# A hybrid layer with 32 experts: TensorE's program for experts 2 to 31 as a loop of ten turns of three experts

## What was changed

TensorE's program for experts 2 to 31 is a loop of ten turns with the code of three experts in it; experts 0 and 1 stay in front of it. The loop's counter goes into the values of the waits for weights and into the addresses of the table reads; the turn before an expert's first block is read from the table again, where it was kept from the expert before.

```diff
--- before.py
+++ after.py
@@ -1187,16 +1187,19 @@
             pe.wait_ge(*L.at("dve", "selb1"))
             L.stage("moe")
 
-            def weights(n, expert):
-
-                return places[(PIECES * expert + n) % PLACES].rearrange("p (k n) -> p k n", k=4)
-
-            def landed(n, expert):
-
-                load = PIECES * expert + n
-                return sems(f"in_place{load % PLACES}"), 16 * (load // PLACES + 1)
-
-            def block_of_rows(turn, expert, start=False):
+            def place_of(n, first):
+
+                return (PIECES * first + n) % PLACES
+
+            def weights(n, first):
+
+                return places[place_of(n, first)].rearrange("p (k n) -> p k n", k=4)
+
+            def landed(n, first, group):
+
+                return sems(f"in_place{place_of(n, first)}"), group * (2 * 16) + 16 * ((PIECES * first + n) // PLACES + 1)
+
+            def block_of_rows(turn, first, group, start=False):
                 L.begin_turn(turn)
 
                 pe.wait_ge(*L.at("act", "GT", back=1))
@@ -1208,8 +1211,8 @@
                            start=True, stop=False)
                 for h_ in range(2):
                     for m in range(2):
-                        w = weights(2 * h_ + m, expert)
-                        pe.wait_ge(*landed(2 * h_ + m, expert))
+                        w = weights(2 * h_ + m, first)
+                        pe.wait_ge(*landed(2 * h_ + m, first, group))
                         for k in range(4 * h_, 4 * h_ + 4):
                             for c_ in range(2):
                                 last = mm(ps[m][64 * c_:64 * c_ + 64, :], xcT[:, k, :], w[:, k % 4, 512 * c_:512 * c_ + 512],
@@ -1236,8 +1239,8 @@
                     mm(ps[2][64 * c_:64 * c_ + 64, :], selb[0:96, :], bias[0:96, 2, 512 * c_:512 * c_ + 512], start=True, stop=False)
                 pe.wait_ge(*L.at("act", "hidT"))
                 for h_ in range(2):
-                    w = weights(4 + h_, expert)
-                    pe.wait_ge(*landed(4 + h_, expert))
+                    w = weights(4 + h_, first)
+                    pe.wait_ge(*landed(4 + h_, first, group))
                     for k in range(4 * h_, 4 * h_ + 4):
                         for c_ in range(2):
                             last = mm(ps[2][64 * c_:64 * c_ + 64, :], hidT[:, k % 4, 64 * (k // 4):64 * (k // 4) + 64],
@@ -1247,26 +1250,30 @@
 
             def last_turn_of(expert):
 
-                return pe.value_load(intab[0:1, BLOCKS + expert:BLOCKS + expert + 1], min_val=1, max_val=BLOCKS - 1)
-
-            def further_blocks(before, last, expert):
+                return pe.value_load(intab[0:1, bass.ds(expert + BLOCKS, 1)], min_val=1, max_val=BLOCKS - 1)
+
+            def further_blocks(before, last, first, group):
 
                 with pe.If(last > before + 1):
                     with pe.Fori(2, SEQ // SLOT + 1) as k:
                         with pe.If(last > before + (k - 1)):
-                            block_of_rows(before + k, expert)
+                            block_of_rows(before + k, first, group)
                 L.turn = None
 
             pe.wait_ge(*L.at("in", "b_part", 9))
-            block_of_rows(1, 0, start=True)
+            block_of_rows(1, 0, 0, start=True)
             L.turn = None
             pe.wait_ge(*L.at("dve", "table"))
             last = last_turn_of(0)
-            further_blocks(0, last, 0)
-            for expert in range(1, E_N):
-                before, last = last, last_turn_of(expert)
-                block_of_rows(before + 1, expert)
-                further_blocks(before, last, expert)
+            further_blocks(0, last, 0, 0)
+            before, last = last, last_turn_of(1)
+            block_of_rows(before + 1, 1, 0)
+            further_blocks(before, last, 1, 0)
+            with pe.Fori(0, GROUPS) as g:
+                for n in range(PHASES):
+                    before, last = last_turn_of(g * PHASES + n + 1), last_turn_of(g * PHASES + n + 2)
+                    block_of_rows(before + 1, n + 2, g)
+                    further_blocks(before, last, n + 2, g)
             n_more = pe.value_load(intab[0:1, 80:81], min_val=0, max_val=MAX_MORE)
 
             L.turn = n_more + E_N + 1
```

## What the kernel has to compute

```python
logits = t @ w_router + b_router
top_v, top_e = lax.top_k(logits, TOP_K)            # 4 of 32 experts for each of 256 tokens
gates = jax.nn.softmax(top_v, axis=-1)
...
a = jnp.minimum(xb @ w_gate[e] + b_gate[e], SWIGLU_LIMIT)      # w_gate, w_up, w_down: 1024 x 1024 float32 each
b = jnp.clip(xb @ w_up[e] + b_up[e], -SWIGLU_LIMIT, SWIGLU_LIMIT)
hid = a * jax.nn.sigmoid(SWIGLU_ALPHA * a) * (b + 1)
y = hid @ w_down[e] + b_down[e]
out = out.at[toks].add(y * gw[:, None])
```

## Baseline

| | before |
|---|---|
| median of three runs | 1397.89 us (1394.49 to 1401.62) |
| profiled execution, its own time | 1394.49 us |
| its span | 1392.6 us |
| TensorE busy, matmuls | 1255.9 us, 90% of the span |
| VectorE, ScalarE, GpSimd busy | 401.7, 260.0, 121.3 us |
| DMA | 459.90 MB, mean 330 GB/s |
| instruction transfers (q8) | 122 packets, 2.00 MB |

### Its profile

One profiled execution on the slowest core, in us unless ns is written; L12 is line 12 of the kernel. 1 busy time (PEld: TensorE's weight loads), 2 busy tenths in 40 slices (PEclk: granted clock), 3 DMA queues, 4 the chain that ended last, 5 costly groups with the idle time before them and its releaser, 6 DMA issues.

```text
span 1392.6 us, 24753 instructions
## 1 busy us (share of the span) xinstructions
PE 1255.9 (90%) x10197; PEld 558.7 (40%) x10197; DVE 401.7 (29%) x896; ACT 260.0 (19%) x501; POOL 121.3 (9%) x168
## 2 busy tenths in 40 slices
PE   5999898568989999999989899888898999999996
PEld 2445454566644334333333234332333334334332
DVE  1255469827865111111111111111121111112112
ACT  2421432336041111111111111000001001001002
POOL 0211540185110000000000000000000000000000
PEclk9999999669988999999999999999999999999998
DMA  9958121010878999999999999999999899979980
GB/s 354 399 175 315 40 61 31 5 34 7 309 271 359 425 426 425 424 426 426 425 424 425 426 425 425 425 425 424 425 425 425 366 425 426 424 320 427 425 355 32
DMA packets 48359, 459.90 MB, mean 330 GB/s; under 512 B 4433, under 2 KB 4833, under 8 KB 22881
## 3 DMA queue, kind: packets, MB, share of 16 engines
q1 hardware_dynamic: 48224, 457.81, 79.7%
HBM read 456.15 MB, written 1.05 MB: 328 GB/s over the span
## 4 chain that ended last, share of the span: by engine, by line
PE 54%; DMA 17%; issue 2%; DVE 2%; ACT 1%; POOL 0%; ACTq 0%; SPq 0%; DVEq 0%; POOLq 0%
PE bank L1215 26%; DMA arena<-in_w_up 14%; PE bank L1243 13%; PE bank L1175 4%; PE bank L1166 3%; DMA arena<-in_w_gate 3%; PE bank L1097 2%; PE bank L1224 1%; PE bank L1207 1%; PE bank L1236 1%; PE bank L1232 0%; ACT arena L1612 0%; PE bank L1052 0%; PE bank L946 0%; PE bank L1040 0%
## 5 line engine op out<-in xcount | busy, mean ns | idle before, releaser
L1215 PE MATMUL bank<-arena 128*64 128x512 f32 x2176 | 487.8, 603 | 26.5 <-DMA arena<-in_w_up 16.4
L1215 PEld LDWEIGHTS bank<-arena 128*64 128x64 f32 x2176 | 154.9, 138 | 342.1 <-issue 287.7
L1243 PE MATMUL bank<-arena 128*64 128x512 f32 x1088 | 239.2, 592 | 0.0
L2319 DVE TENSOR_SCALAR arena<-bank 128x512 f32<-128x512 f32 x34 | 23.6, 693 | 424.7 <-PE bank L1215 424.7
L1243 PEld LDWEIGHTS bank<-arena 128*64 128x64 f32 x1088 | 75.9, 136 | 140.6 <-issue 138.0
L715 PE MATMUL bank<-arena 128*128 128x512 f32 (+1 forms) x320 | 123.1, 538 | 0.0
L715 PEld LDWEIGHTS bank<-arena 128*128 128x128 f32 x320 | 60.2, 193 | 58.1 <-issue 55.3
L2250 DVE TENSOR_SCALAR arena<-arena 96x64 bf16<-96x64 f32 x35 | 8.8, 251 | 235.4 <-PE bank L1243 235.4
L1175 PE MATMUL bank<-arena 64*128 64x512 f32 x280 | 69.6, 614 | 0.8 <-ACT arena L1612 0.8
L1604 ACT ACTIVATE arena<-arena 128x512 f32<-128x512 f32 x34 | 21.5, 632 | 230.0 <-DVE arena L2319 229.8
L1166 PE MATMUL bank<-arena 128*128 128x64 bf16 x1680 | 62.9, 198 | 1.1 <-DVE arena L2246 1.1
(11 more groups left out here) (351 smaller groups left out, 1034.5 us busy)
## 6 DMA issues: line engine op xcount, KB each, us to landing
arena<-in_w_gate SPq DMA_DIRECT2D x64, 2048.0 KB, 28.5
arena<-in_w_up SPq DMA_DIRECT2D x64, 2048.0 KB, 25.7
arena<-in_w_down SPq DMA_DIRECT2D x64, 2048.0 KB, 27.3
arena<-in_w_ada SPq DMA_DIRECT2D x12, 2048.0 KB, 9.5
arena<-in_wfm SPq DMA_DIRECT2D x20, 512.0 KB, 3.7
arena<-in_wz SPq DMA_DIRECT2D x4, 1024.0 KB, 13.8
arena<-in_w_out SPq DMA_DIRECT2D x2, 2048.0 KB, 8.1
arena<-in_x SPq DMA_DIRECT2D x2, 1024.0 KB, 7.7
```

Of the source, the lines that this page charges most:

```text
L1215: last = mm(ps[m][64 * c_:64 * c_ + 64, :], xcT[:, k, :], w[:, k % 4, 512 * c_:512 * c_ + 512], start=False, stop=(k == KT - 1))
L1243: last = mm(ps[2][64 * c_:64 * c_ + 64, :], hidT[:, k % 4, 64 * (k // 4):64 * (k // 4) + 64], w[:, k % 4, 512 * c_:512 * c_ + 512], start= ...
L2319: v.tensor_scalar(hid[0], ps[0][:, :], LIMIT, None, ALU.min).then_inc(*L.mark("a"))
```

## Forecast, written ahead of the run

The weight stream was taken to bound the expert stage until about 1,070 us, then TensorE; three jumps back at about 2.5 us, put at 7 us, gave 1397.9 + 7 = 1405 us, range 1,391 to 1,421 us.

## Timing with the edit

Slower: a run takes 4.2% more time than it did.

The changed kernel takes 1459.35 us (1453.01 to 1462.27) against 1399.76 us for the kernel before on the same chip (medians of four runs each): a ratio of 1.0417, 95% interval 1.0357 to 1.0477. The forecast was 1,405 us.

A forecast was written before the change was run, and what follows sets the result against it.

The forecast's parts named there:

- the size of a jump back: TensorE's jump back after every third expert: about the cost of a change of expert, 2.5 to 3.4 us.
- the slack of the weight stream: Before 1,070 us, the added ten or so gaps fall mostly into the 5.05 us between 30.86 and 25.81.
- The direction: Whole kernel: chance of slower 0.50, within half a per cent 0.38, faster 0.12.
- the waits with computed values: TensorE's six added waits: matmuls already hide such waits, with no idle time ahead of the next block from 1084.77 to 1110.58.
- The idle times at every third expert's forward jump: Gaps at forward jumps, 2.53 and 3.40 us in the last stretch, probably stay beside the added jumps back.
- The second table read: Added to TensorE's queue for each expert; the no-slowdown case, 1,392 to 1,398 us, has the table reads hidden.

## Looking back

### Why the prediction was wrong

**The main cause.** TensorE's loop over three experts has six copies of a block's code in its body, and the jump back to its start stalls TensorE's sequencer for 6.1 to 7.7 us, nine times. Together with the forward jump right before it, over the code for further blocks, which has already used up the 4.5 us that the sequencer is ahead of the array, that leaves the array idle for 10.7 to 12.1 us per turn (5.63 us in the one turn without that forward jump): idle time ahead of a block's first product rose from 27.0 to 102.5 us. With the loop written out, and everything else of the change but the computed values of waits and read addresses kept, the kernel took 1403.4 us, 0.5% above the kernel before, instead of 1459.4 us, 4.2% above it. With six experts in a turn, where waits and addresses are computed too, four jumps back instead of nine left 1.1%.

**Where the sum failed: the size of a jump back.** The prediction put it at 2.5 to 3.4 us, "about the same" as the idle times seen at forward jumps, and counted three of them for 7 us. It took what the array showed for what the sequencer spent. The kernel before has the sequencer's own row for the forward jump behind the idle time of 2.53 us:

```profile
L1254 PEldq COMPARE_BRANCH  x1: 5929/5929/5929, 1183.8 to 1183.8; - x1
```

That stall is 5.93 us; the products end at 1188.24 us, so 4.4 us of it lay under them. A second stall behind the first finds nothing left to hide under, and costs its full length: 11 us, not 5 or 6 us, for the pair.

**Where it failed a second time: the slack of the weight stream.** The prediction let the gaps before 1,070 us vanish in the 5.05 us by which an expert that waits for weights took longer than one that does not. About 11 us per turn, with some 2.6 us of slower products behind each, is more than the weight stream left: TensorE fell behind from the first jump on and never waited for weights again (0.0 us ahead of the gate and up products, 26.5 us before). So all nine jumps lay on the path that sets the end, not three. The expert stage took 957.8 us with the loop written out, 970.2 us with four jumps back and 1,010.9 us with nine: the first four jumps cost 12.4 us in all, the other five 40.7 us.

**What held.** The direction held: the jumps back make the kernel slower. The matmuls do hide the waits with computed values: the second block of a turn is followed by the next after 25.8 to 26.6 us, and a block before that waited for nothing took 25.8 us. The idle times at every third expert's forward jump did stay when the loop was written out. The second table read, which the prediction took as hidden, is so except behind a stalled jump: written out with both reads, the kernel was 0.48% slower than before (interval 0.21 to 0.75%).

**Why the jump takes so long.** Code comes by DMA in packets of 16 KB (2.00 MB in 122 packets before the change). The change has ten copies of a block's code where the kernel before has 64, and still fetches 140 packets, because its loop's body is not kept from turn to turn. Here are the transfers from one turn's first block to the next one's in the change (667.42 to 760.09 us), over three experts of the program that is written out (655.56 to 738.77 us), and under the change's first jump back (566.5 to 573.74 us):

```profile
q8 instruction: 10, 0.16, 0.8%
...
q8 instruction: 8, 0.13, 0.6%
...
q8 instruction: 2, 0.03, 2.9%
```

So every turn of the change fetches as many packets as three experts that are written out, and two more. The jump back waits for packets: two begin under it, 3.1 and 3.6 us after it began, and it ends about 1.4 us behind the second. Under the jump back of 6.14 us without a long forward jump ahead there is one, and one under the first jump back of a loop with five copies whose last expert has no code for further blocks (5.9 us). A loop with three copies in its body, without those for further blocks, jumped back in 0.22 us; in its last five turns, from 560 to 985 us, no packet came at all, and the whole kernel moved 78.

The Trainium skill, "Runtime: NRT & Kernel Launch", section "Instruction fetch mechanics", says that a taken branch whose target lies outside "the current 2-page window" forces a DMA fetch of the target page before execution can continue; the packets under the long jumps agree with the fetch. The window does not fit: if six copies come in eight packets, three make about four (an estimate from these runs), and the jump back over them needed no fetch; the measurement decides. The same section gives TensorE room for 2,048 instructions. By that figure, as an estimate from the page: a block has 164 matmuls and as many weight loads, so six copies make 1,968 instructions without register work, at the edge, and three make 984, which the runs agree with. Five copies make 1,640 and would fit, but the loop with five copies fetched nine packets in a turn and stalled. Where the edge lies, and whether the forward jumps in the longer bodies move it, stays open.

The full weight stream is the smaller part of a jump's length. With hardly any weights moved the jump back still took 4.7 us, against 7.5 us in the change and 4.9 us with a quarter of the weights moved. The first packet begins 0.5 to 1.1 us after such a jump then, not 3.0 to 3.7 us, so the stream adds the wait ahead of the packets. What the time between the last packet and the end of the jump, 1.4 us and more, consists of stays open.

### What to carry to other kernels

A loop is cheap as long as its body is still held when it jumps back, and dear when it is not: in this kernel 0.22 us with three blocks of code in the body, 6 to 8 us with five or more. The instruction transfers show which of the two it is: a body that is held brings no packets while it runs. Before a long program is made a loop, keep code that is seldom run out of the body, or make the body shorter; a loop over the 18 experts that never need a further block, with these inputs, was even 0.4% faster than the kernel before (interval 0.06 to 0.7%), with the forward jumps of these experts gone as well.

Read the cost of a jump from the sequencer's rows, not from the array's idle time: the idle time is what is left after the queued matmuls, and two stalls in a row share one lead. And a stage with slack takes small stalls for nothing only until they add up to the slack; from there on each one counts in full.

### What the runs showed of the hardware that was not expected

A jump on TensorE's sequencer took 0.08 us when not taken, 0.22 us to code that was held, and up to 7.7 us to code that was not; a jump back of that kind still took 4.7 us with hardly any weight traffic. A taken forward jump does not by itself drop code that is held: in the loop for further blocks of the change, forward jumps over a block's code and jumps back over it, one right behind the other, took 0.22 us each.

The idle times also slowed the products behind them. Here are one idle time, the beginning of the block behind it, and the block after that (columns: busy time of PE, PEld, DVE, ACT, POOL, then granted clock, DMA share, GB/s):

```profile
1229.60:1241.30 11.70, 0.00 (x0) 0.00 (x0) 0.00 (x0) 0.60 (x1) 0.00 (x0) 0.64 1.01 416
1241.37:1245.00 3.63, 3.63 (x12) 1.35 (x14) 0.00 (x0) 0.00 (x0) 0.00 (x0) 0.50 1.01 424
...
1269.77:1295.59 25.82, 25.82 (x167) 9.98 (x164) 4.35 (x11) 2.71 (x5) 0.00 (x0) 1.00 0.38 157
```

The granted clock fell while TensorE stood idle (a mean of 0.64), was at the lower of its two levels, 0.50 or 1.2 GHz, at the beginning of the block behind, and at the upper, 1.00 or 2.4 GHz, in the next. The block behind the idle time took 28.40 us instead of 25.82 us.
